# Rows of u and v fetched together in a PEER layer, with repeated experts in shared tiles

**Profile.** One profiled execution on the slowest core, in us unless ns is written; L12 is line 12 of the kernel. 1 busy time (PEld: TensorE's weight loads), 2 busy tenths in 40 slices (PEclk: granted clock), 3 DMA queues, 4 the chain that ended last, 5 costly groups with the idle time before them and its releaser, 6 DMA issues.

```text
span 761.9 us, 6944 instructions; the slowest of 8 cores (758.8 to 761.9 us)
## 1 busy us (share of the span) xinstructions
PE 497.8 (65%) x3035; PEld 234.9 (31%) x3035; DVE 187.6 (25%) x355; ACT 66.3 (9%) x110; POOL 98.8 (13%) x106
## 2 busy tenths in 40 slices
PE   1899887767998698678655546765564070077665
PEld 1457444345785342122100101111023070071001
DVE  5226100003120010000000001003848999720001
ACT  2235200000020011010000000001030000010000
POOL 0000300000000000000000000000041386443330
PEclk9969899988999999889756575766685655558555
DMA  8999999999999999999999999999999999999994
GB/s 257 344 345 338 343 346 346 342 330 348 342 346 342 342 351 341 344 325 348 345 345 348 342 346 345 343 338 348 342 333 348 339 326 339 344 319 324 322 335 157
DMA packets 23138, 254.26 MB, mean 334 GB/s; under 512 B 3160, under 2 KB 3288, under 8 KB 3674
## 3 DMA queue, kind: packets, MB, share of 16 engines
q1 hardware_dynamic: 13636, 189.67, 72.7%
q0 software_dynamic: 9472, 64.15, 24.9%
HBM read 257.92 MB, written 0.26 MB: 339 GB/s over the span
## 4 chain that ended last, share of the span: by engine, by line
DMA 60%; PE 23%; DVE 11%; issue 2%; POOL 1%; ACT 1%; DVEq 0%; POOLq 0%; ACTq 0%
DMA weight_ring<-weights 44%; PE psum L481 23%; DMA weight_ring<-peer_v,expert_index_once 10%; DVE weight_ring L1508 3%; DMA weight_ring<-peer_u,expert_index 3%; DMA x_normed<-peer_v,expert_index_once 2%; DMA h_features<-peer_v,expert_index_once 1%; POOL weight_ring L448 1%; DMA x_normed<-x_in 1%; DVE h_features L1435 1%; DVE norm_stats L1123 1%; DVE h_features L1508 1%; DVE decays L1465 1%; DVE decay_logs L1409 1%; DVE decays L1408 1%
## 5 line engine op out<-in xcount | busy, mean ns | idle before, releaser
L481 PE MATMUL psum<-h_features,weight_ring 128*128 128x256 f32 (+1 forms) x512 | 107.8, 375 | 20.3 <-DMA weight_ring<-weights 20.3
L481 PEld LDWEIGHTS psum<-h_features,weight_ring 128*128 128x128 f32 x512 | 94.1, 213 | 44.4 <-DMA weight_ring<-weights 20.7
L481 PE MATMUL psum<-weight_ring,transposed_a 128*32 128x512 f32 x384 | 72.3, 873 | 47.5 <-DMA weight_ring<-weights 46.1
L481 PE MATMUL psum<-weight_ring,h_features 128*32 128x512 f32 (+1 forms) x640 | 71.5, 577 | 17.9 <-DMA weight_ring<-weights 17.9
L481 PE MATMUL psum<-decay_logs,decays 128*128 128x32 f32 (+2 forms) x160 | 30.4, 381 | 62.8 <-DVE decay_logs L1500 44.3
L1508 DVE SCALAR_TENSOR_TENSOR weight_ring<-weight_ring,x_normed 128x2048 f32<-128x2048 f32 x24 | 54.3, 2288 | 6.1 <-DMA weight_ring<-peer_u,expert_index 6.0
L481 PE MATMUL psum<-weight_ring,decay_logs 128*32 128x256 f32 (+1 forms) x192 | 44.6, 498 | 10.1 <-DMA weight_ring<-weights 10.1
L481 PEld LDWEIGHTS psum<-decay_logs,decays 128*128 128x128 f32 (+1 forms) x160 | 29.9, 290 | 65.4 <-issue 46.1
L481 PE MATMUL psum<-weight_ring,expert_weight_sel 128*32 128x512 f32 x192 | 38.4, 907 | 17.5 <-DMA weight_ring<-peer_v,expert_index_once 16.4
L448 POOL DMA_INDIRECT x_normed<-peer_u,expert_index x4 | 4.8, 1198 | 318.9 <-DVE expert_index L1380 318.0
L448 POOL DMA_INDIRECT weight_ring<-peer_u,expert_index x24 | 39.4, 1641 | 29.4 <-DVE weight_ring L1508 24.5
(11 more groups left out here) (258 smaller groups left out, 382.2 us busy)
## 6 DMA issues: line engine op xcount, KB each, us to landing
weight_ring<-weights SPq DMA_DIRECT2D x89, 2048.0 KB, 26.5
x_normed<-x_in SPq DMA_DIRECT2D x2, 1024.0 KB, 8.7
x_normed<-keys POOLq DMA_DIRECT2D x1, 1024.0 KB, 14.6
weight_ring<-peer_u,expert_index POOLq DMA_INDIRECT x24, 18.5
weight_ring<-peer_v,expert_index_once POOLq DMA_INDIRECT x24, 10.1
na_bias_table<-na_bias POOLq DMA_DIRECT2D x1, 320.0 KB, 9.9
decays<-w_rank SPq DMA_DIRECT2D x1, 256.0 KB, 17.3
out<-folded_tmp SPq DMA_DIRECT2D x1, 256.0 KB, 2.0
```

The lines of the kernel that those rows point to most:

```text
L481: return pe.matmul(dst, lhs, rhs, start=start, stop=stop, skip_group_check=True)
```

**Starting point.**

| | before |
|---|---|
| time, median of 3 runs | 764.34 us (763.35 to 766.55) |
| the profiled execution: time, span | 763.66 us, 761.9 us |
| TensorE matmul busy | 497.8 us (65%) |
| VectorE busy | 187.6 us (25%) |
| GpSimd busy | 98.8 us (13%) |
| DMA packets, bytes, rate | 23138, 254.26 MB, 334 GB/s |
| hardware queue (weights and the like) | 189.67 MB |
| software queue (the gathers and the like) | 64.15 MB |
| chain that ended last | DMA 60%, PE 23%, DVE 11% |

**Task.**

```python
def peer(x, w_q, sub_keys, u, v):                    # 8 heads, 16 experts per head and token
    q = (x @ w_q).reshape(bsz, s, 8, 2, 128)
    sc = einsum('bshpk,hpnk->bshpn', q, sub_keys)
    val, idx = top_k(sc, 16)
    cand = val[..., 0, :, None] + val[..., 1, None, :]
    cand_idx = idx[..., 0, :, None] * 128 + idx[..., 1, None, :]
    top_val, top_pos = top_k(cand, 16)
    expert = take_along_axis(cand_idx, top_pos)      # of 16384, each with a row of u and one of v
    gate = softmax(top_val)
    hid = einsum('td,ted->te', x, u[expert])         # u, v: 16384 x 2048
    w = gate * gelu(hid)
    return einsum('te,ted->td', w, v[expert])
...
ple = (p @ w_ple) * sigmoid(h @ w_ple_gate)
h = layer_norm(ALPHA * h + peer(h) + ple)
```

**Change tried.** u and v lie side by side in HBM, so one row of 16 KB holds both of an expert. A slot's gather brings both parts, 2 MB with all 128 rows, into one of seven homes: VectorE computes the hidden value from the u part, ScalarE its gelu, VectorE a block of weights, and TensorE adds the v part, so that a home comes free once its unit is added. Slots 0 to 2 fetch all their picks. In the other 29, picks of an expert that these 29 slots hold more than once are skipped; those experts are fetched once, by rank, in four shared tiles of 128 behind slots 9, 14, 19 and 24. For a shared tile TensorE turns the u part and multiplies it with all 32 tokens, and a matrix of gates (moved to the places by list_experts) picks the weights. For this the look-up of ranks (turn_picks, count_experts, rank_experts, look_up) stands as a whole behind tile pg 13 and ahead of the first hidden value, and slot 3 and the ones after it are fetched only when it is done. list_experts, before behind the last ple tile, stands behind the adding of slot 2. The order of units ends with slot 31 and slot 30; slot 31's u comes ahead of slot 30, and its v last. The waits on earlier gathers (CLOSER) are set anew.

```diff
@@ the plan of the fetches @@
-ROWS_RING = 6
-U_RING = 2 + ROWS_RING
-V_RING = U_RING + (RING - ROWS_RING) + 2
-CLOSER = ((14, 4), (4, 5))
+PLAIN = 3
+SHARED = 4
 TURN = 9
+CODES = 3 * SHARED
+OWN_TILE, SHARED_TILE = 0, 1
+SHARED_AFTER = (9, 14, 19, 24)
+LATE_V, LAST = SLOTS - 1, SLOTS - 2
+def _units():
+    order = []
+    for g in range(SLOTS - 2):
+        order.append((OWN_TILE, g))
+        if g in SHARED_AFTER:
+            order.append((SHARED_TILE, SHARED_AFTER.index(g)))
+    return order + [(OWN_TILE, LATE_V), (OWN_TILE, LAST)]
+UNITS = _units()
+HOMES = 7
+OWN_AT = {g: n for n, (kind, g) in enumerate(UNITS) if kind == OWN_TILE}
+FETCHES = ([(n, "both") for n in range(len(UNITS) - 2)] +
+           [(OWN_AT[LATE_V], "u"), (OWN_AT[LAST], "both"), (OWN_AT[LATE_V], "v")])
+def _added():
+    order, held = [], None
+    for n, (kind, g) in enumerate(UNITS):
+        if kind == SHARED_TILE:
+            held = n
+            continue
+        if g != LATE_V:
+            order.append(n)
+        if held is not None:
+            order.append(held)
+            held = None
+    return order + [OWN_AT[LATE_V]]
+ADDED = _added()
+ADDED_AT = {n: i + 1 for i, n in enumerate(ADDED)}
+CLOSER = ((29, 3), (20, 4))
+HIDDEN_ORDER = [g for kind, g in UNITS if kind == OWN_TILE]
+HIDDEN_AT = {g: i for i, g in enumerate(HIDDEN_ORDER)}
+LIST_AT = 3
@@ homes @@
+        def home(n):
+            if n % HOMES < 2:
+                return (xn, h_t)[n % HOMES][:]
+            a = (PAIRS + n % HOMES - 2) % (RING // 2) * 2 * TILE
+            return ring[:, a:a + 2 * TILE]
+        def of_u(n, a=0, b=D):
+            return home(n)[:, a:b]
+        def of_v(n, a=0, b=D):
+            return home(n)[:, D + a:D + b]
@@ GpSimd @@
-            for n in range(2 * SLOTS):
-                g = n % SLOTS
-                if n < SLOTS:
-                    if n == 1:
-                        pool.wait_ge(picks_coded, 1)
-                    elif 2 <= n < U_RING:
-                        pool.wait_ge(tile_used, GATHERS + n - 2 - RING + 1)
-                    elif n >= U_RING:
-                        pool.wait_ge(hidden_done, n - U_RING + 1)
-                    pool.indirect_dma_start(
-                        out=rows_slot(n), out_offset=None, in_=peer_u,
-                        in_offset=bass.IndirectOffsetOnAxis(ap=experts[:, g:g + 1], axis=0),
-                    ).then_inc(gathered[rows_place(n)], 16)
-                    continue
-                if g == 0:
-                    pool.wait_ge(once_ready, 1)
-                if g < RING - ROWS_RING:
-                    pool.wait_ge(tile_used, GATHERS + ROWS_RING + g - RING + 1)
-                elif g == RING - ROWS_RING:
-                    pool.wait_ge(looked_up, OWN // 4)
-                elif g == RING - ROWS_RING + 1:
-                    pool.wait_ge(lookup_taken, OWN // 4)
-                elif g < V_RING:
-                    pool.wait_ge(hidden_done, SLOTS - V_RING + g + 1)
-                else:
-                    pool.wait_ge(rows_used, g - V_RING + 1)
+            for at, (n, part) in enumerate(FETCHES):
+                kind, g = UNITS[n]
+                if n == 1:
+                    pool.wait_ge(picks_kept, 1)
+                elif 2 <= n < HOMES:
+                    pool.wait_ge(tile_used, 2 * (PAIRS - RING // 2 + n - 2) + 2)
+                elif n >= HOMES and part != "v":
+                    pool.wait_ge(rows_used, ADDED_AT[n - HOMES])
+                if (kind, g) == (OWN_TILE, PLAIN):
+                    pool.wait_ge(own_ready, 1)
+                if (kind, g) == (SHARED_TILE, 0):
+                    pool.wait_ge(shared_ready, 1)
                 for since, apart in CLOSER:
-                    if g >= since:
-                        last = n - apart
-                        pool.wait_ge(gathered[rows_place(last)], 16 * rows_count(last))
+                    if at >= since:
+
+                        last = FETCHES[at - apart][0]
+                        pool.wait_ge(gathered[last % HOMES], 16 * (last // HOMES + 1))
                         break
+                index = (experts_shared if kind == SHARED_TILE else experts if g < PLAIN else experts_own)[:, g:g + 1]
+                dst, src, done = home(n), experts_in, gathered[n % HOMES]
+                if part != "both":
+
+                    pool.wait_ge(halves_ready, 1)
+                    src = experts_in.rearrange("e (h d) -> (e h) d", h=2)
+                    index = halves[:, 0:1] if part == "u" else halves[:, 1:2]
+                    dst, done = (of_u(n), late_u) if part == "u" else (of_v(n), done)
                 pool.indirect_dma_start(
-                    out=rows_slot(n), out_offset=None, in_=peer_v,
-                    in_offset=bass.IndirectOffsetOnAxis(ap=experts_v[:, g:g + 1], axis=0),
-                    bounds_check=NKEYS * NKEYS - 1, oob_is_err=False,
-                ).then_inc(gathered[rows_place(n)], 16)
+                    out=dst, out_offset=None, in_=src,
+                    in_offset=bass.IndirectOffsetOnAxis(ap=index, axis=0),
+                    bounds_check=(1 if part == "both" else 2) * NKEYS * NKEYS - 1, oob_is_err=False,
+                ).then_inc(done, 16)
@@ TensorE @@
+                pe.wait_ge(rows_coded, 1)
-                    ins = mm(bank(0, 3 * P, 3 * P + 2 * SLOTS), by_token(place_of, t),
-                             tile_of[:, t * 2 * SLOTS:(t + 1) * 2 * SLOTS], t == 0, t == OWN - 1)
+                    ins = mm(bank(0, t * CODES, (t + 1) * CODES), by_token(place_of, t),
+                             tile_of[:, t * CODES:(t + 1) * CODES], True, True)
                 ins.then_inc(listed, 1)
-            def place_weights():
-                pe.wait_ge(weights_placed, 1)
-                for t in range(OWN):
-                    ins = mm(bank(0, t * SLOTS, (t + 1) * SLOTS), by_token(place_of, t),
-                             tile_w[:, t * SLOTS:(t + 1) * SLOTS], True, True)
-                    if t % 16 == 15:
-                        ins.then_inc(weights_moved, 1)
+            def hidden_of_shared(n, j):
+                pe.wait_ge(gathered[n % HOMES], 16 * (n // HOMES + 1))
+                pe.wait_ge(list_taken, 1)
+                for q in range(4):
+                    if 4 * j + q >= 2:
+                        pe.wait_ge(u_taken, 4 * j + q - 1)
+                    for i in range(4):
+                        a = (4 * q + i) * P
+                        ins = pe.transpose(bank(q % 2, i * P, (i + 1) * P), of_u(n, a, a + P), ident)
+                    ins.then_inc(u_turned, 1)
+                if j > 0:
+                    pe.wait_ge(shared_gelu, j)
+                for k in range(KC):
+                    if k % 4 == 0:
+                        pe.wait_ge(u_taken, 4 * j + k // 4 + 1)
+                    ins = mm(bank(6, 0, OWN), turned_u[:, k * P:(k + 1) * P],
+                             t_a[:, k % 4 * P + k // 4 * OWN:k % 4 * P + (k // 4 + 1) * OWN], k == 0, k == KC - 1)
+                ins.then_inc(shared_hidden, 1)
+            def add_rows(n, first, last):
+                kind, g = UNITS[n]
+                if kind == OWN_TILE:
+                    pe.wait_ge(gathered[n % HOMES], 16 * (n // HOMES + 1))
+                    pe.wait_ge(weights_ready, HIDDEN_AT[g] + 1)
+                    w = w_sel[:, g * OWN:(g + 1) * OWN]
+                else:
+                    pe.wait_ge(shared_weights, g + 1)
+                    w = w_shared[:, g * OWN:(g + 1) * OWN]
+                for c in range(FOLD):
+                    ins = mm(bank(LIGHT_BANK["y"], 0, FW, OWN * c, OWN * (c + 1)), w, of_v(n, c * FW, (c + 1) * FW), first, last)
+                ins.then_inc(rows_used, 1)
-            after[AT["pg", 12]].append(count_experts)
-            after[AT["pg", 13]].append(turn_picks)
-            after[AT["pg", 14]].append(rank_experts)
-            after[AT["pg", 15]].append(look_up)
-            after[AT["ple", 1]] += [last_gains, list_experts]
+            after[AT["pg", 13]] += [turn_picks, count_experts, rank_experts, look_up]
+            after[AT["ple", 1]].append(last_gains)
 ...
-            place_weights()
-            pe.wait_ge(weights_ready, 2)
-            for g in range(SLOTS):
-                n = SLOTS + g
-                pe.wait_ge(gathered[rows_place(n)], 16 * rows_count(n))
-                for c in range(FOLD):
-                    ins = mm(bank(LIGHT_BANK["y"], 0, FW, OWN * c, OWN * (c + 1)), w_sel[:, g * OWN:(g + 1) * OWN],
-                             rows_slot(n, c * FW, (c + 1) * FW), g == 0, g == SLOTS - 1)
-                ins.then_inc(rows_used, 1)
+            for n, (kind, g) in enumerate(UNITS):
+                if n == LIST_AT:
+                    list_experts()
+                if kind == SHARED_TILE:
+                    hidden_of_shared(n, g)
+                    continue
+                if g == LATE_V:
+                    continue
+                add_rows(n, n == 0, False)
```

(141 more changed lines are left out.)

67 lines of the change are left out of this document (30 added, 37 removed).

**Effect.** Slower: a run takes 0.88% more time than it did.

The changed kernel takes 771.45 us (median of 4 runs, 769.02 to 772.10), against 764.08 us; the ratio is 1.0088, with a 95% interval of 1.0065 to 1.0110. It became 7 us slower.

What follows compares the result with a forecast made beforehand. The kernel was taken as bound by its 16 DMA engines where the change acts: 764.3 us, less 8.6 for bytes and 3 for longer rows and a shorter last stretch, plus 4 for two waits, gives 756.7 us, range 748.5 to 766.

Steps and rivals of the forecast that it cites:

- Bytes: Gather queue: u too leaves repeats out, 3656 rows of 16 KB, 59.9 MB; 2.8 MB less, 8.6 us at 332 GB/s.
- the sum: Whole kernel: 764.3 - 8.6 - 3 + 4 = 756.7 us.
- Longer rows may give 3 us: Expert gathers: longer rows and a shorter last stretch at 314 GB/s may save 3 us more.
- just fit: Ahead of slot 3: ranks looked up about 581 us, while weights and three slots feed the DMA engines to about 587 us.
- The gap at the list: First shared tile waits for list_experts, 13.9 us of matmuls: ready near 617 us, queued rows ending near 621 us.
- Both gaps together: Waits for the rank look-up and for list_experts: with little in flight, 4 us charged for the two places.
- VectorE's 2.29 us a slot: VectorE's work per slot: claimed well under the 5 us in which a tile lands.
- The tail after the last row stays: End of the kernel: the time after the last row lands was claimed to stay as before.

**Why the prediction was wrong.**

The forecast was 756.7 us, faster; measured were 771.45 us, slower (ratio 1.0088). **The main cause:** the change makes gathers wait for other engines in a kernel that had kept its DMA engines full, and it puts more work behind the last rows. From 570 to 740 us the DMA engines of the mean core stand idle for 10.8 us where it was 2.3 us; these 8.5 us use up the 7.8 us that the saved bytes are worth. The end then comes 4.2 us later after the last rows (12.6 us against 8.3 us). With two plain slots more, the list later, most of the shared tiles' matmuls left out and the last slot's hidden value left out, the idle time was 5.3 us and the kernel took 764.12 us against 767.57 us before on the same chip (ratio 0.9957): the waits and the tail, and not the transfers, had turned the gain into a loss.

In the two profiles the mean core ends 3.5 us later (763.9 against 760.4 us): its last rows land 0.7 us earlier, where idle time and saved transfer add up to 0.7 us later, and the tail is 4.2 us longer. The slowest core ends 5.3 us later (767.2 against 761.9 us). So of the 7.4 us between the medians some 3.5 us are those of the mean core, and the rest, about half, lies in how far the slowest core falls behind the others, see below.

**Bytes: right.** Forecast were 2.8 MB fewer. The gather queue moves 60.49 MB on the mean core from 540 us on, before 63.14 MB: 2.65 MB, 7.8 us at 340 GB/s, where the sum had 8.6 us.

**"Longer rows may give 3 us": wrong.** From 570 to 740 us the mean core moved 335 GB/s at a share of 0.987 before and 318 GB/s at 0.936 after: about 340 GB/s over the busy share both times, although places are skipped by the bounds check after the change. The 314 GB/s seen in the stretch up to 753 us was in part idle time of the engines, not a price of 8 KB rows. The equality holds for the whole stretch only. Right behind the look-up gap, from 590 to 610 us, the engines were full and moved 322 GB/s (before 336 GB/s), and in the two stretches with gaps they moved about 353 GB/s over the busy share. With two plain slots more, and so without the gap at 580 us, it was 344 GB/s from 590 to 610 us, so the low rate goes with the gap and not with the length of the rows; why is open.

**The look-up gap, forecast to "just fit": wrong by 3 us.** Slot 3 may be fetched only once the ranks are looked up. The forecast of that time was nearly exact, own experts at 581 us, measured 577 to 582 us; the forecast of how long the rows at hand last, to 587 us, was not. In the profile the DMA share falls from about 575 us on, to 0.18 on the worst core from 580 to 585 us. With slots 3 and 4 fetched ahead of the look-up this idle time was 0.1 us instead of 3.0, but the ratio only went to 1.0063 (1.0046 to 1.0079), and 0.84 MB more had to be moved (2.5 us at 340 GB/s).

**The gap at the list: mis-sized.** The list's 13.9 us of matmuls (13.8 measured) and the fetch of the first shared tile near 617 us (614 to 619) were foreseen. Both gaps together were charged with 4 us and cost 6.0 us of idle time. What was overlooked is that the list also keeps TensorE from adding slots 3 and on, so that their homes stay taken: at the gap the experts of the shared tile were ready at 617.6 us and slot 3 was added at 617.8 us, so either alone would have held the gather until then.

**The homes behind the list: not in the sum at all.** VectorE's 2.29 us a slot was compared with the 5 us in which a tile lands, and the case was closed. But in the new order a home comes free only after VectorE, ScalarE and TensorE have all had their turn, and each takes its work in order. At a shared tile TensorE has transposes and matmuls (3.1 and 3.7 us) ahead of the next own slot, and VectorE stands idle for their result 9 to 10 us, four times, ahead of the next slot's hidden value, for which TensorE then waits. Between 630 and 740 us GpSimd waited 43.9 us for TensorE on the slowest core (4.3 us before), and the DMA engines of the mean core idled 4.6 us against 1.6 us before. With those transposes and matmuls mostly left out this fell from 2.6 to 0.7 us up to 700 us, and the ratio was 1.0043, of which not all is owed to this edit: 1.7 us of idle time went ahead of the first shared tile. Whether VectorE's wait alone does it, and would go if the shared tile's weights were made a slot or two later, was not tried. From 700 us on the idle time did not fall; the waits on earlier gathers stand there too, and which of the two holds the rest was not tried either.

**"The tail after the last row stays": wrong by 4 us.** Before, everything but one unit of matmuls was done when the last rows came: 2.0 us to the sum with the residual. Now u and v of slot 30 come in one gather, and its product (2.29 us), gelu, weights and two units of matmuls follow: 6.7 us, and 13.1 us to the end against 8.9 us. With that hidden value left out it was 4.4 us to the sum, and the ratio was 1.0022 (1.0006 to 1.0038), the lowest of any single edit, though the intervals of the later list (1.0018 to 1.0057) and of the lighter shared tiles (1.0026 to 1.0060) overlap with it.

**Gaps can't be mended one at a time.** Moving the list and the shared tiles back emptied the gap at 610 to 630 us and filled 630 to 700 us with 5.1 us of idle time. With five plain slots added to that, the engines were full to 630 us, and the same 5.1 us stood behind it (ratio 1.0042, 1.0026 to 1.0058). Wherever it stood, the list's 14 us of TensorE left about 16 us between two gathers, since the seven units behind the list hold all seven homes.

**The slowest core: not in the sum.** Over the executions the slowest core of the changed kernel was 5.6 us above the mean core (769.2 against 763.6 us, 4 executions, in which it was core 6, 1, 1 and 4); in the kernel before it was 1.9 us (763.9 against 762.1 us, 22 executions, on the chip of four of the experiments). In the profile after, core 0 stood at a share of 0.52 from 580 to 585 us while core 1 moved 370 GB/s:

```profile
580.00:585.00 5.00, 3.08 (x16) 0.73 (x16) 4.69 (x16) 0.72 (x2) 4.06 (x3) 0.73 0.52 182
```

```profile
580.00:585.00 5.00, 4.63 (x20) 1.12 (x20) 4.69 (x16) 0.20 (x1) 3.16 (x3) 0.66 0.92 370
```

One stretch of 5 us proves little, since core 1 also reached 387 GB/s in a stretch in which both were busy. Over the profiles of all eight kernels, from 570 to 740 us in stretches of 5 us, a core whose own share was 0.9 or more moved 386 GB/s over its busy share while its neighbour (0 and 1, 2 and 3, and so on) stood under 0.7 (35 stretches), 338 GB/s while the neighbour was at 0.9 or more (1750), and 350 GB/s where the neighbour was busy and some other core stood under 0.7 (92). This agrees with the Trainium skill, HBM Reference, Specifications (TRN2), by which two cores share the bandwidth of one HBM domain and each has about 358 GB/s when both stream. The 338 GB/s here lie 6% under that. A gap on one core is so partly used by another, which helps the mean and not the slowest. That the gaps cause the spread is argued from this, not shown: with the four edits in one kernel it was 3.7 us, against 2.8 us in the kernel before on that chip, but with any one of them alone it was still 4.6 to 5.2 us.

**What to carry to other kernels.**

In a kernel whose DMA engines are full, saved bytes are worth their transfer time only if every gather can still be issued as early as before: list for each what it newly waits for, and compare the issue times with the rows in flight, not the busy times of the engines. Where one gather brings data that two engines use in turn, its buffer is held through both turns and everything that stands between them in program order, on either engine: look for an engine that stands idle for a shared result while work that is ready lies behind it. For the last gather both turns are tail. A gap that is filled comes back at the next wait of the same chain; measure the idle DMA time by stretches and add it up. Where the time is that of the slowest core, look at the mean core and at the distance to it separately.

**What the runs showed of the hardware.**

Rows of 16 KB went no faster than rows of 8 KB: about 340 GB/s over the busy share in both, from 570 to 740 us with all cores streaming. While its neighbour stood under a share of 0.7, a core moved 386 GB/s over its busy share, against 338 GB/s with the neighbour busy. The profile's HBM read total is the same on all cores, 257.92 MB before and 266.31 MB after, whatever the gathers moved (59.84 to 61.00 MB after); it rose by 8.39 MB, the size of four more tiles of 2 MB (32 tiles each of u and v at 1 MB before, 36 of 2 MB now), while the bytes moved fell. It behaves as if skipped places were counted as read, and is no measure of what a bounds check saves.
